# A hybrid attention and retention layer: the own tiles' retention laid over four attention halves instead of five

## What was changed

`R` is 4. Each of the four projection units of a tile (8 matmuls) is now one slice of one half, in the order qr, gate, kr, vr, so that the projections fill the halves 0 to 63 and the halves 64 to 95 are without them. The remaining retention steps are spread over the halves anew on each engine: the matmuls that make a tile's output (`ret_out`) move to the tile after next, its norm on ACT is cut in two, and the stores and the waits for tile buffers go with them. The number of attention halves, and every instruction's size, stay as they were; the weights of the feed-forward (`load_down`) are still loaded from half 81 on.

```diff
-    own_units = [[(what, NHALO + 1 + i) for what in ("gate", "vr", "qr", "kr")] for i in range(16)]
+    own_units = [[(what, NHALO + 1 + i) for what in ("qr", "gate", "kr", "vr")] for i in range(16)]
...
-            e.wait_ge(s_pj, place["kr", P_OWN + i - 3] + 1)
+            e.wait_ge(s_pj, place["vr", P_OWN + i - 3] + 1)
...
-    R = 5
-    part = (0, 6, 13, 19, 26, 32)
+    R = 4
...
-            if r == 0 and own(i - 3):
+            if r == 3 and own(i - 3):
                 gated_out(i - 3)
...
             if own(i):
-                for u, lo, hi in chunks(i, r):
-                    pe_product(e, u, lo, hi)
+                pe_product(e, own_units[i][r])
             if H:
                 value(*divmod(H - 1, 2))
+            if r == 0 and own(i - 2):
+                ret_out(P_OWN + i - 2)
             if r == 1 and own(i - 1):
                 rotated(P_OWN + i - 1)
-            if r == 1 and own(i - 2):
+            if r == 2 and own(i - 2):
                 pe_kv(e, P_OWN + i - 2)
             if r == 3 and own(i - 1):
                 ret_scores(P_OWN + i - 1)
-            if r == 4 and own(i - 1):
-                ret_out(P_OWN + i - 1)
...
-        def out_norm(i):
+        def out_norm(i, heads):
             e.wait_ge(s_rsd, i + 1)
-            for h in range(4):
+            for h in heads:
...
-            ins.then_inc(s_rn, 1)
+            if h == 3:
+                ins.then_inc(s_rn, 1)
...
-            if r == 0 and own(i - 2):
+            if r == 0 and own(i - 1):
+                act_read(e, ("vr", P_OWN + i - 1))
+            if r == 0 and own(i - 3):
+                out_norm(i - 3, (0, 1))
+            if r == 1 and own(i - 2):
                 out_copy(i - 2)
-            if r == 1 and own(i):
+            if r == 1 and own(i - 3):
+                out_norm(i - 3, (2, 3))
+            if r == 2 and own(i):
                 act_read(e, ("gate", P_OWN + i))
-            if r == 2 and own(i):
-                act_read(e, ("vr", P_OWN + i))
             if r == 2 and own(i - 1):
                 turned(i - 1)
             if r == 3 and own(i - 2) and i - 2 < 15:
                 act_state(e, P_OWN + i - 2)
-            if r == 3 and own(i - 2):
-                out_norm(i - 2)
...
-            if r == 0 and own(i - 1):
-                dve_read(e, ("kr", P_OWN + i - 1))
+            if r == 0 and own(i - 2):
+                q_decayed(i - 2)
+                scores_decayed(i - 2)
+            if r == 1 and own(i):
+                dve_read(e, ("qr", P_OWN + i))
+            if r == 3 and own(i - 2):
+                dve_state(e, P_OWN + i - 2)
+            if r == 3 and own(i):
+                dve_read(e, ("kr", P_OWN + i))
+            if H < NH:
+                weights(*divmod(H, 2))
+            if r == 1 and own(i - 2):
+                out_stats(i - 2)
             if r == 2 and own(i):
                 dve_read(e, ("gate", P_OWN + i))
-            if r == 2 and own(i - 2):
-                dve_state(e, P_OWN + i - 2)
-            if r == 1 and own(i - 2):
-                out_stats(i - 2)
-            if r == 3 and own(i - 1):
-                q_decayed(i - 1)
-            if r == 4 and own(i - 1):
-                scores_decayed(i - 1)
-            if H < NH:
-                weights(*divmod(H, 2))
-            if r == 3 and own(i):
-                dve_read(e, ("qr", P_OWN + i))
...
-            if r == 0 and own(i - 1):
-                pool_combine(e, ("kr", P_OWN + i - 1))
-            if r == 4 and own(i):
+            if r == 1 and own(i):
                 pool_combine(e, ("qr", P_OWN + i))
+            if r == 2 and own(i - 3):
+                out_gated(i - 3)
             if r == 2 and own(i - 2):
                 out_scales(i - 2)
-            if r == 4 and own(i - 2):
-                out_gated(i - 2)
+            if r == 3 and own(i):
+                pool_combine(e, ("kr", P_OWN + i))
```

More of the change, by code:

```diff
@@ L1535, in pool_second @@
                 if b == 0:
-                    e.wait_ge(s_pj, place["kr", P_OWN + 15] + 1)
+                    e.wait_ge(s_pj, place["vr", P_OWN + 15] + 1)
                 load_down(e, b)
```

## What the kernel has to compute

```python
u = x @ w_in          # q_a, k_a, v_a (attention), q_r, k_r, v_r, g_r (retention), 512 columns each
# A: 8 heads x 64, three branches (window, dilation): (128,1), (512,4), (2048,16)
logits = q @ k.T * 64 ** -0.5 + bias
p = softmax(logits); o = p @ v                # branches are mixed by their denominators
# B: 4 heads x 128, chunks of 128 positions
scores = (q @ k.T) * decay
o_inner = scores @ v
o_cross = (q @ state) * gamma ** (n + 1)
state = gamma ** C * state + (k * gamma ** (C - 1 - n)).T @ v
y_ret = silu(g_r) * headnorm(o_inner + o_cross)
# then: concat(o_att, y_ret) @ w_out, layer norm, x @ w_up, relu squared, @ w_down, layer norm
```

## Baseline

| | |
|---|---|
| time, median of 3 runs (lowest to highest) | 1264.22 us (1258.24 to 1381.41) |
| profiled execution: its own time | 1258.08 us |
| its span on the slowest core (core 1) | 1256.5 us |
| spans of the eight cores | 1229.8 to 1256.5 us |
| PE busy | 1068.3 us (85%) |
| DVE busy | 524.5 us (42%) |
| POOL busy | 533.4 us (42%) |
| ACT busy | 387.7 us (31%) |
| first and last attention score matmul start (L1300) | 358.8 us, 614.6 us |
| last projection matmul of the own tiles (L592) starts | 573.9 us |

### One profiled run, no edit

The page is one execution under the profiler, slowest core; times in us unless marked ns, Lnnn a source line. Parts: engine busy times, 40 slices in busy tenths (PEclk is TensorE's granted clock), DMA queues, the critical chain, the costliest instruction groups (busy, mean ns, idle before and its releaser), DMA issues.

```text
span 1256.5 us, 22236 instructions; the slowest of 8 cores (1229.8 to 1256.5 us)
## 1 busy us (share of the span) xinstructions
PE 1068.3 (85%) x6982; PEld 538.9 (43%) x6982; DVE 524.5 (42%) x1169; ACT 387.7 (31%) x615; POOL 533.4 (42%) x632
## 2 busy tenths in 40 slices
PE   2989889998589999986344899989998999889995
PEld 0455345443345555554222444434444444445342
DVE  0234234444658888887422005620464026700122
ACT  0313222231126767766312331123212321123000
POOL 2044343321015676586315571237423752246332
PEclk9989889999589999997567899999999999989998
DMA  9985969992156578655886792239422962057001
GB/s 161 164 120 78 137 125 174 209 188 70 49 142 152 151 151 188 168 142 135 175 233 159 120 154 63 84 84 151 94 68 87 152 114 84 34 94 126 1 34 51
DMA packets 83296, 152.83 MB, mean 122 GB/s; under 512 B 10508, under 2 KB 37896, under 8 KB 82160
## 3 DMA queue, kind: packets, MB, share of 16 engines
q0 software_dynamic: 27584, 74.27, 37.6%
q1 hardware_dynamic: 53288, 68.74, 19.4%
q10 hardware_dynamic: 2312, 8.41, 1.7%
HBM read 189.98 MB, written 35.66 MB: 180 GB/s over the span
## 4 chain that ended last, share of the span: by engine, by line
PE 69%; DMA 10%; DVE 6%; POOL 6%; issue 5%; ACT 3%; POOLq 1%; SPq 0%; DVEq 0%; ACTq 0%
PE pp L1741 18%; PE pp L1716 16%; PE pp L592 15%; PE pp L568 5%; DMA arenaX<-w_in 4%; PE pp L1689 4%; PE pp L1300 2%; DMA arenaZ<-ln2b 2%; DMA arenaY<-xgrp 1%; PE pp L1730 1%; POOL arenaY L1976 1%; DMA arenaX<-xpair 1%; DMA arenaY<-FSC 1%; ACT arenaX L1377 1%; PE pp L619 1%
## 5 line engine op out<-in xcount | busy, mean ns | idle before, releaser
L592 PE MATMUL pp<-arenaX,arenaY 128*128 128x512 bf16 (+2 forms) x1080 | 243.8, 369 | 4.5 <-DVE arenaY L747 2.3
L1716 PE MATMUL pp<-arenaY 128*128 128x512 bf16 x1024 | 234.5, 388 | 9.9 <-ACT arenaY L1796 9.2
L1741 PE MATMUL pp<-arenaX,arenaY 128*128 128x512 bf16 x1024 | 223.1, 379 | 0.0
L1976 POOL TENSOR_TENSOR arenaY<-arenaY 128x512 bf16<-128x512 f32 x128 | 132.5, 1035 | 130.1 <-ACT arenaY L1813 129.2
L1716 PEld LDWEIGHTS pp<-arenaY 128*128 128x128 bf16 x1024 | 99.2, 99 | 128.9 <-issue 20.6
L1741 PEld LDWEIGHTS pp<-arenaX,arenaY 128*128 128x128 bf16 x1024 | 99.7, 98 | 118.4 <-issue 0.4
L848 POOL TENSOR_TENSOR arenaY<-arenaY 128x256 bf16<-128x256 f32 (+4 forms) x76 | 47.0, 619 | 241.5 <-DVE arenaY L762 240.5
L592 PEld LDWEIGHTS pp<-arenaX,arenaY 128*128 128x128 bf16 x1080 | 96.7, 98 | 115.9 <-issue 23.8
L1377 ACT ACTIVATE arenaX<-pp,negm 128x1024 bf16<-128x1024 f32 x96 | 106.9, 1114 | 95.3 <-PE pp L1300 82.8
L1813 ACT ACTIVATE arenaY<-pp 128x512 f32<-128x512 f32 x128 | 76.4, 597 | 163.8 <-PE pp L1716 122.3
L568 PE MATMUL pp<-arenaY,arenaX 128*128 128x512 bf16 x384 | 95.7, 402 | 28.3 <-DMA arenaX<-w_in 24.1
(11 more groups left out here) (208 smaller groups left out, 1373.2 us busy)
## 6 DMA issues: line engine op xcount, KB each, us to landing
arenaY<-w_up POOLq DMA_DIRECT2D x64, 512.0 KB, 5.5
arenaX<-VV SPq DMA_DIRECT2D x69, 130.0 KB, 4.1
arenaY<-xgrp POOLq DMA_DIRECT2D x8, 1024.0 KB, 15.6
arenaX<-w_down POOLq DMA_DIRECT2D x8, 1024.0 KB, 9.5
arenaX<-w_in POOLq DMA_DIRECT2D x7, 1024.0 KB, 27.7
arenaX<-xpair POOLq DMA_DIRECT2D x13, 512.0 KB, 12.2
arenaZ<-xo SPq DMA_DIRECT2D x10, 512.0 KB, 4.2
y_p<-arenaZ ACTq DMA_DIRECT2D x10, 512.0 KB, 2.7
```

What stands on the lines that cost most here:

```text
L592: ins = e.matmul(out[:, c0:512], lhsT=x_t[:, c, :], rhs=wj[j][:, c, c0:512], start=c == 0, stop=c == 7)
L1716: ins = e.matmul(ps[use % 4], lhsT=wup[rk % 4][:, k % 2, c, :], rhs=x1T[:, c, :], start=c == 0, stop=c == 7)
L1741: ins = e.matmul(ps[use % 4], lhsT=hT[:, c, t * 128:(t + 1) * 128], rhs=wdn[:, c, half * 512:(half + 1) * 512], start=c == 0, stop=c == 31)
L1976: e.tensor_tensor(out=hT[:, k, :], in0=relu_t[hk % 2], in1=relu_t[hk % 2], op=ALU.mult).then_inc(s_hT, 1)
```

## Measured

New time over old: 1.0101, so slower.

The changed kernel takes 1.0101 times the kernel before (95% interval 1.0079 to 1.0123), about 12.7 us more. The lowest times are 1272.27 us after and 1258.24 us before. Some executions of either kernel ran with one die at a lower clock (up to 1365 and 1381 us); they are left out of the ratio and of all that follows.

A forecast was written before the change was run, and what follows sets the result against it. It took TensorE to bound the stretch with projections and the one-score-buffer round the rest: 18 us saved, 27 added, 9 more in sum, of which 5 was taken. It predicted 1266 us, range 1253 to 1279.

The forecast's parts named there:

- TensorE bounds the stretch with projections; a tile comes to about 12.3 us, sixteen to 197: Second stage beside projections: TensorE-bound tiles fall from 13.45 to about 12.3 us; sixteen take 197 us, 18 less.
- The tail has 32 halves, 71 us, 27 more: Stretch without projections: 32 halves at some 2.14 us, plus 2 to 3 for last retention; 71 us, up from 43.8.
- One score buffer sets the pace of the end stretch: Halves without projections: the round scores to exponential to scores sets the pace, 2.03 us at its quietest.
- The sum is 9; as the placing may remove more waiting than that, 5 is taken: Whole second stage: the terms sum to 9 us more; 5 was taken because new placing may remove more waiting.
- Nothing behind the stage changes: Kernel after the second stage: no change in time was forecast there.
- With tiles of 11.6 us and a tail at 2.03 us a half, the stage is 8 us shorter: Strongest opposite case, second stage: all TensorE idle time goes, the stage is 8 us shorter, the time 1253 us.
- the chance of "within 2%": Whole kernel: chance 0.86 of a time within 2%, 0.05 of faster and 0.09 of slower by over 2%.

## Review

### Why the prediction was right, and what in it was not

**The main cause.** The changed kernel is slower because 16 more of the 96 attention halves (32 instead of 16) now run without projections beside them; such halves are called bare here. A half beside projections cost the stage 1.43 us: a tile with five halves took 13.40 us, one with four 11.97. At the end, where nothing lies beside it, each of the 16 cost 1.97 us: the end stretch grew from 37.4 to 68.9 us. The stretch with projections gave back only 21.2 us. That leaves 10.5 of the 12.7 us on the median core. The two numbers per half explain most of the 10.5 (16 times 0.54 is 8.6). A collision of two loads with the first read-back of the branch sums is worth 2.6 us: with those loads later, halves 32 to 39 took 24.6 us instead of 27.2. The kernel then took 1.0079 times the kernel before instead of 1.0101, two ratios whose intervals overlap. The rest of the loss comes behind the last exponential: 0.9 us on core 1, the slowest, and 4.4 us on the median core.

**A part of the price is the clock.** The shortest rounds of bare halves, exponential to exponential, take 1.81 to 1.83 us at a granted TensorE clock of 1.00 (in the kernel before, and where bare halves were put amidst the tiles) and 2.01 to 2.03 us at 0.50 (in the end stretch of both kernels). Eight score matmuls, which lie in that round, take 0.41 and 0.62 us. The end stretch ran at 0.50 for 61.6 us instead of 34.1. So about 3 of the 8.6 us (16 times 0.20) are paid to the low clock. At full clock the bare half would still have been the dearer one, by some 0.3 us (an estimate: 1.97 less 0.20, against 1.43).

**What bears it out, and how far.** Bare halves put amidst the tiles instead of at the end didn't escape the price: a tile then took 14.46 us instead of 11.97, and the kernel 1.0154 times the kernel before. The kernel before with one of its five slices emptied, and its matmuls moved into the other four, took 1.0215; that figure includes longer waits for VectorE around the fuller slices. Where five slices were used with the new places and no bare halves, it took 1.0073 and a tile 13.94 us. So in the five-half layout bare halves cost about 0.8%, or 0.52 us each in a tile, near the 0.54 us above (the two kernels also differ in where qr and kr are read and the output is gated). But the kernel without bare halves did not come back to 1.000 either: its projections' stretch is 12.8 us longer than before, by waits for VectorE. For the changed kernel itself the trace speaks against such waits as the main cause: its tile is shorter by more than one half's 0.86 us of TensorE work, and TensorE is busy 39.37 of 40 us in the quiet part. It isn't free of them: in halves 40 to 63 TensorE is busy for 64.25 of 68.76 us, which leaves some 0.8 us a tile idle. What the new places alone cost with four halves a tile can't be measured apart, as 16 tiles fill only 64 of the 96 halves.

**Point by point.**

- *TensorE bounds the stretch with projections; a tile comes to about 12.3 us, sixteen to 197.* The sixteen took 197.5 us on the median core and 200.1 on core 1. The saving, forecast as 18, was 21.2 and 17.5 us. A quiet tile, at 11.97 us, was shorter than forecast, and the collision at halves 35 to 37 took part of it back.
- *The tail has 32 halves, 71 us, 27 more.* From the last projection to the last values it took 72.1 us on core 1, where it had been 43.8: 28 more. So this step held. Counted from exponential to exponential, on the median core, it is 31.5 more.
- *One score buffer sets the pace of the end stretch.* This step was wrong as a cause, though its 2.03 us were right. With a second buffer a block still took 4.03 us, by a chain over exponential, weights, combining and values. With that chain broken too it took 4.20 us, by VectorE's three instructions and the values. The three orders come out within 5% of each other, so no single one of these chains is the limit. The prediction also took the round as a fixed time, where 0.20 of its 2.03 us hang on the clock. What a better end stretch would take stays open.
- *The sum is 9; as the placing may remove more waiting than that, 5 is taken.* This discount is the step that failed: the sum of the terms was nearer. The measured change is 12.7 us. The new placing did remove waiting, but a new wait came with it, of 2.6 us on the median core and 3.8 on core 1: the loads issued once a tile fell on half 32. The prediction had no term for it.
- *Nothing behind the stage changes.* Nearly so on core 1, with 0.9 us. On the median core 4.4 us came in behind the last exponential. In a kernel whose end stretch had a second score buffer and another order of VectorE's steps, moving the four loads of `w_down` from half 81 and on to half 66 and on made that part 5.4 us shorter. So these loads are the likely reason; in the changed kernel itself this isn't shown.
- *With tiles of 11.6 us and a tail at 2.03 us a half, the stage is 8 us shorter.* This was the rival forecast. Its tiles came near in halves 40 to 63 (11.97 us), but all sixteen took 12.3 us on average. Its sum also left out the 2 to 3 us for the last retention that the main sum has; with them it gives 6 us.

The range and the chance of "within 2%" held. That the forecast saving and cost, 18 and 27 us, leave a sum so near the measured one (21.2 and 31.5) is in part luck, as their errors run against each other. The time was on the side that was forecast and over twice as far from the kernel before as the 5 us taken.

### What to carry to other kernels

When work that waits on a chain of engines is laid beside work that fills TensorE, count both prices of one piece: what it adds beside the filler, and what it takes alone. Here they were 1.43 and 1.97 us, and packing the filler denser moved 16 pieces from the first price to the second. TensorE's busy share in the dense stretch rose, and the kernel got slower. Look at the clock too: in the end stretch, with TensorE busy for 42.43 of 73 us, it was granted 0.56 on average, and a round took 2.03 us instead of the 1.83 at full clock. And when a period changes, look again at everything that is issued once a period: here a pair of loads slid in front of a read-back that had cost 0.60 us of waiting.

### What the hardware showed that was not expected

- A VectorE multiply of 128x1024 bf16 took 0.69 us with GpSimd idle and 1.37 us when it started while GpSimd multiplied a 128x512 tile. Where it had started first, it took 0.69 us too.
- Two loads of 256 KB each, issued 2.1 and 1.5 us ahead of twelve reads of 65 KB, turned a wait of 0.60 us for the first of them into one of 4.04 us. With these loads moved behind the reads it was 0.8 us (all core 1). The median time from issue to landing of these reads rose from 2.0 to 4.8 us.
- Eight score matmuls of 64 rows (128 columns each) took 0.41 us at clock 1.00 and 0.62 us at 0.50, half as long again and not twice. A round of exponential and scores went from 1.83 to 2.03 us.
